# A gated convolution, attention keys and reciprocals held elsewhere in a hybrid decoder layer on eight cores

## The diff under test

The gated convolution's products are scaled, multiplied and tapped in the PSUM banks in which TensorE left them; only one gate and the running sum of taps lie in SBUF. The two scalings of the gate and the input become one with the squared factor. A head's keys are asked for in two halves with a semaphore each, and the query's low part, with its gate rows, moves from the transfers of the first scores to those of the second ones. The order of the requests for keys, values and wide operands changes. Four memsets move from GpSimd to VectorE. The reciprocals of the attention's sums and the negated maxima are written to PSUM. One weight slab fewer is split in `project` and one more in `attend`. In the last stage squares are added in pairs on VectorE ahead of the final sum on TensorE. Lines taken out of the class Conv are left out here.

```diff
+CONV_BANKS = (3, 4, 5, 3, 2, 4, 6)
...
-AHEAD = FIRST_CONV + EARLY_CONV + PLACES - 2
+AHEAD = FIRST_CONV + EARLY_CONV + 1
...
+    STEPS = TAPS + 1
+
+    def __init__(self, nc, m, k, psum):
+        self.nc, self.k, self.psum = nc, k, psum
+        self.c_gate = m.sb("c_gate", [P, W])
         self.mixed = m.sb("conv_mixed", [P, Q])
         self.w = m.sb("w_conv", [P, TAPS, KT])
         self.rstd = m.sb("rstd_own", [P, W])
+        self.rstd_sq = m.sb("rstd_own_squared", [P, W])
         self.scaled = m.sem("conv_scaled")
         self.step = m.sem("conv_step")
 
...
+    def bank(self, n):
+
+        return (KV_OUT + KT + n) % RING if n < EARLY_CONV else CONV_BANKS[n - EARLY_CONV]
+
+    def product(self, n):
+        return self.psum[:, self.bank(n), 0:W]
+
+    def scale(self, dve, n):
 
         i, part = n // 3, n % 3
...
+        v, bank = self.nc.vector, self.product(n)
+        if part == 0:
+            if i >= 1:
+                dve.wait_ge(self.scaled, 3 * i - 1)
+            v.tensor_tensor(self.c_gate[:, :], bank, self.rstd_sq[:, :], ALU.mult).then_inc(self.scaled, 1)
+        elif part == 1:
+            dve.wait_ge(self.scaled, 3 * i + 1)
+            v.tensor_tensor(bank, bank, self.c_gate[:, :], ALU.mult).then_inc(self.scaled, 1)
+        else:
+            gate = bank[:, HALO:W]
+            v.tensor_tensor(gate, gate, self.rstd[:, HALO:W], ALU.mult).then_inc(self.scaled, 1)
+
+    def convolve(self, dve, i, back):
         v, done = self.nc.vector, self.STEPS * i
...
+        dve.wait_ge(self.scaled, 3 * i + (3 if back == TAPS else 2))
+        if done + back > 0:
+            dve.wait_ge(self.step, done + back)
+        if back < TAPS:
+
+            weight = self.w[:, TAPS - 1 - back, i:i + 1]
+            seen = self.product(3 * i + 1)[:, HALO - back:HALO - back + Q]
+            if back == 0:
+                v.tensor_scalar(self.mixed[:, :], seen, weight, None, ALU.mult).then_inc(self.step, 1)
             else:
...
+                v.scalar_tensor_tensor(self.mixed[:, :], seen, weight, self.mixed[:, :], ALU.mult,
+                                       ALU.add).then_inc(self.step, 1)
+        else:
+            v.tensor_tensor(self.k["y"][:, i, :], self.product(3 * i + 2)[:, HALO:W], self.mixed[:, :],
+                            ALU.mult).then_inc(self.step, 1)
+
+    def released(self, pe, n):
+
+        i, part = n // 3, n % 3
+        if part == 0:
+            pe.wait_ge(self.scaled, n + 1)
+        else:
+            pe.wait_ge(self.step, self.STEPS * i + (TAPS if part == 1 else TAPS + 1))
+
+    def last_in(self, bank, end):
+
+        return max(n for n in range(end) if self.bank(n) == bank)
...
+                    if key[1] == 0:
+                        dve.wait_ge(rstd_copied, 2)
+                    conv.scale(dve, key[1])
+                    if key[1] % 3 == 2:
+                        for back in range(conv.STEPS):
+                            conv.convolve(dve, key[1] // 3, back)
...
+                    gate_lows()
                     dve.wait_ge(rstd_copied, 1)
-                    gate_lows()
+                    v.tensor_tensor(conv.rstd_sq[:, :], conv.rstd[:, :], conv.rstd[:, :],
+                                    ALU.mult).then_inc(rstd_copied, 1)
...
-    DIVIDE_SLOTS = (0, 2, 4)
+    DIVIDE_SLOTS = (1, 2, 3)
...
+        neg_max = psum[:, 7, SPREAD * P:SPREAD * P + SPREAD]
+        rden_ps = psum[:, 7, SPREAD * P + 8:SPREAD * P + 8 + THIRD]
...
+            def own_gates(h):
+                return d["gate_rows"][2:4, h:h + 1, SEQ - Q:SEQ].rearrange("r h t -> (r h) t")
+
+            def load_half(h, half):
+
+                s, rows, cols = h % KEYS, slice(HD * h, HD * (h + 1)), slice(SEQ // 2 * half, SEQ // 2 * (half + 1))
                 if h >= KEYS:
-                    sp.wait_ge(scored, GROUPS * (h - KEYS + 1))
-                f_own = d["gate_rows"][2:4, h:h + 1, SEQ - Q:SEQ].rearrange("r h t -> (r h) t")
-                f_key = d["gate_rows"][0:2, h:h + 1, :].rearrange("r h t -> (r h) t")
-                if h < KEYS:
-
-                    sp.dma_start(k_b[SHIFT:ONE_ROW, s, :].bitcast(F32), d["one_rows"]).then_inc(keys_loaded[s], DMA)
-                for to, src in ((halves(k_b[0:HD, s, :]), stored(d["k_hi"], rows)), (k_b[ONE_ROW:ROWS, s, :], f_key),
-                                (q_c[0:HD, s, :], d["q_hi"][rows, HALO:W]), (q_b[0:HD, s, :], d["q_lo"][rows, HALO:W]),
-                                (q_c[F_ROW:ONE_ROW, s, :], f_own), (q_b[F_ROW:ONE_ROW, s, :], f_own)):
-                    if src is f_own and h == 0:
+                    sp.wait_ge(scored, GROUPS * (h - KEYS) + GROUPS // 2 * (half + 1))
+                f_key = d["gate_rows"][0:2, h:h + 1, cols].rearrange("r h t -> (r h) t")
+                done = keys_loaded[half][s]
+                if half == 0:
+                    sp.dma_start(q_c[0:HD, s, :].bitcast(F32), d["q_hi"][rows, HALO:W]).then_inc(done, DMA)
+                sp.dma_start(k_b[0:HD, s, cols].bitcast(F32), d["k_hi"][half, rows, :]).then_inc(done, DMA)
+                sp.dma_start(k_b[ONE_ROW:ROWS, s, cols].bitcast(F32), f_key).then_inc(done, DMA)
+                if half == 0:
+                    if h < KEYS:
+                        sp.dma_start(k_b[SHIFT:ONE_ROW, s, :].bitcast(F32), d["one_rows"]).then_inc(done, DMA)
+                    if h == 0:
                         sp.wait_ge(ones_set, 2)
-                    sp.dma_start(to.bitcast(F32), src).then_inc(keys_loaded[s], DMA)
+                    sp.dma_start(q_c[F_ROW:ONE_ROW, s, :].bitcast(F32), own_gates(h)).then_inc(done, DMA)
 
             def load_wide(h):
                 s = h % 2
                 rows = slice(HD * h, HD * (h + 1))
                 if h >= 2:
                     sp.wait_ge(scored, GROUPS * (h - 1))
-                for to, src in ((q_a[0:HD, s, :], d["q_hi"][rows, HALO:W]), (q_a[HD:P, s, :], d["q_hi"][rows, HALO:W]),
-                                (halves(k_a[0:HD, s, :]), stored(d["k_hi"], rows)),
-                                (halves(k_a[HD:P, s, :]), stored(d["k_lo"], rows))):
+                for to, src in ((halves(k_a[0:HD, s, :]), stored(d["k_hi"], rows)),
+                                (halves(k_a[HD:P, s, :]), stored(d["k_lo"], rows)),
+                                (q_a[0:HD, s, :], d["q_hi"][rows, HALO:W]), (q_a[HD:P, s, :], d["q_hi"][rows, HALO:W]),
+                                (q_b[0:HD, h % KEYS, :], d["q_lo"][rows, HALO:W]),
+                                (q_b[F_ROW:ONE_ROW, h % KEYS, :], own_gates(h))):
...
-            load_keys(0)
-            load_keys(1)
+            load_half(0, 0)
+            load_half(0, 1)
+            load_half(1, 0)
+            load_half(1, 1)
             load_wide(0)
+            load_values(0)
             sp.dma_start(g_out[:, :], a["g_out"]).then_inc(gain_loaded, DMA)
-            load_values(0)
-            load_keys(2)
+            load_half(2, 0)
+            load_half(2, 1)
             load_wide(1)
             load_values(1)
             for n in range(FIRST_O, FIRST_O + RAW):
                 slabs.load(sp, KV_SLABS + n)
-            for h in range(2, HEADS):
-                if h == HEADS - 1:
+            for h in range(HEADS - 1):
+                if h + KEYS < HEADS:
+                    load_half(h + KEYS, 0)
+                if h >= 1:
+                    load_values(h + 1)
+                if h + KEYS < HEADS:
+                    load_half(h + KEYS, 1)
+                if h == HEADS - 3:
                     for n in own_slabs[-len(SLAB_SLOTS):]:
                         slabs.load(sp, KV_SLABS + n + RAW)
-                if h + 1 < HEADS:
-                    load_keys(h + 1)
-                load_wide(h)
-                load_values(h)
+                if h + 2 < HEADS:
+                    load_wide(h + 2)
...
-            g.memset(q_b[SHIFT:ROWS, :, :].bitcast(F32), 1.0)
-            g.memset(q_c[SHIFT:ROWS, :, :].bitcast(F32), 1.0).then_inc(ones_set, 1)
-            pool.wait_ge(ones_set, 1)
-            g.memset(q_c[SHIFT:F_ROW, :, :].bitcast(F32), 0.0).then_inc(ones_set, 1)
-            pool.wait_ge(ones_set, 2)
-            g.memset(shift[:, :, :].bitcast(F32), 0.0).then_inc(shift_zeroed, 1)
...
-                    pe.wait_ge(keys_loaded[s], DMA * (6 * (h // KEYS + 1) + 1))
+                    pe.wait_ge(keys_loaded[0][s], DMA * (4 * (h // KEYS + 1) + 1))
+                if g == GROUPS // 2:
+                    pe.wait_ge(keys_loaded[1][s], 2 * DMA * (h // KEYS + 1))
...
-            taps = []
+            taps = [(EARLY_CONV // 3, back) for back in range(TAPS)]
 
             def convolve_some(steps):
                 for _ in range(min(len(taps), steps)):
-                    i, step = taps.pop(0)
-                    conv.convolve(dve, i, [step])
+                    conv.convolve(dve, *taps.pop(0))
 
             def mix_conv(n):
-                if (EARLY_CONV + n) % 3 == 0:
```

(95 more changed lines are left out.)

## The computation

```python
h = rmsnorm(x, g_mix[l])
z = h @ w_in[l]
gb, gc, xc = z[..., :o1], z[..., o1:o2], z[..., o2:o3]
q, k, v = ...                      # 8 heads of 64
y_conv = gb * causal_dwconv(gc * xc, w_conv[l])          # 3 taps
log_f = jax.nn.log_sigmoid(f_logit + b_f[l])
y_attn = fox_attention(q, k, v, log_f)   # logits q.k/8 + F[t] - F[s], F = cumsum(log_f), causal
mix = concat([rmsnorm(y_conv, g_conv_out[l]), rmsnorm(y_attn, g_attn_out[l])])
x = x + mix @ w_o[l]
h = rmsnorm(x, g_ffn[l])
u = causal_dwconv(h @ w_up[l], w_ffn_conv[l])
a, g = u[..., :D_FF], u[..., D_FF:]
x = x + (jax.nn.silu(g) * a) @ w_down[l]
return rmsnorm(x, g_final)
```

## Where the time went without the edit

| what | before |
|---|---|
| median of 3 runs | 601.88 us (599.06 to 602.57) |
| the profiled execution's own time | 598.93 us |
| its span, slowest core (core 5) | 597.2 us |
| spans of the cores | 588.8 to 597.2 us |
| mean granted TensorE clock of the cores | 0.981 to 0.993 |
| TensorE matmul busy | 571.3 us (96%) |
| VectorE, ScalarE, GpSimd busy | 61%, 52%, 45% |

### One profiled run, no edit

One profiled execution on the slowest core, in us unless ns is written; L12 is line 12 of the kernel. 1 busy time (PEld: TensorE's weight loads), 2 busy tenths in 40 slices (PEclk: granted clock), 3 DMA queues, 4 the chain that ended last, 5 costly groups with the idle time before them and its releaser, 6 DMA issues. The chain is left out here.

```text
span 597.2 us, 10959 instructions; the slowest of 8 cores (588.8 to 597.2 us)
## 1 busy us (share of the span) xinstructions
PE 571.3 (96%) x4254; PEld 545.2 (91%) x4254; DVE 364.2 (61%) x599; ACT 307.7 (52%) x498; POOL 269.6 (45%) x165
## 2 busy tenths in 40 slices
PE   7999999999999987989979999999999999999995
PEld 6899899899998987988878999999999999999995
DVE  2885665365625655787887986587545455554553
ACT  4827144045142533077947688586555454545432
POOL 5341030030006977257535463788654655565401
PEclk9999999999999999999979999999999999999996
DMA  8575432532746798989968980583945554564001
GB/s 233 196 209 178 177 142 106 176 128 120 212 177 169 188 230 181 227 276 198 202 157 185 235 229 2 172 302 120 343 163 178 212 184 146 202 212 142 1 1 71
DMA packets 50684, 104.23 MB, mean 175 GB/s; under 512 B 5388, under 2 KB 25516, under 8 KB 50476
## 3 DMA queue, kind: packets, MB, share of 16 engines
q1 hardware_dynamic: 50344, 103.26, 58.3%
q10 hardware_dynamic: 288, 0.27, 0.1%
HBM read 84.32 MB, written 19.19 MB: 173 GB/s over the span
## 5 line engine op out<-in xcount | busy, mean ns | idle before, releaser
L206 POOL TENSOR_TENSOR w_lo<-w_raw,w_hi 128x1024 fp32r<-128x1024 f32 (+1 forms) x69 | 167.5, 2439 | 138.9 <-ACT w_hi L199 121.9
L199 ACT ACTIVATE w_hi<-w_raw 128x1024 fp32r<-128x1024 f32 (+1 forms) x72 | 75.5, 1057 | 56.6 <-PE psum L86 49.0
L84 PE MATMUL psum<-h_hi,w_hi 128*128 128x258 f32 x352 | 100.1, 284 | 0.0
L86 PE MATMUL psum<-h_hi,w_lo 128*128 128x258 f32 x352 | 99.7, 283 | 0.0
L85 PE MATMUL psum<-h_lo,w_hi 128*128 128x258 f32 x352 | 99.3, 282 | 0.0
L1050 POOL TENSOR_TENSOR p_lo<-p_sb,p_hi 128x516 fp32r<-128x516 f32 x37 | 49.1, 1333 | 55.3 <-ACT p_hi L1191 54.9
L84 PE MATMUL psum<-w_hi,x_hi 128*128 128x260 f32 x256 | 72.8, 284 | 0.0
L86 PE MATMUL psum<-w_hi,x_lo 128*128 128x260 f32 x256 | 72.4, 283 | 0.0
L85 PE MATMUL psum<-w_lo,x_hi 128*128 128x260 f32 x256 | 72.2, 282 | 0.0
L85 PEld LDWEIGHTS psum<-h_lo,w_hi 128*128 128x128 f32 x352 | 66.9, 190 | 0.0
L84 PEld LDWEIGHTS psum<-h_hi,w_hi 128*128 128x128 f32 x352 | 66.7, 189 | 0.0
(11 more groups left out here) (200 smaller groups left out, 1557.6 us busy)
## 6 DMA issues: line engine op xcount, KB each, us to landing
w_raw<-in_w_up SPq DMA_DIRECT2D x44, 512.0 KB, 5.3
dn_raw<-in_w_down SPq DMA_DIRECT2D x22, 512.0 KB, 3.8
v_d<-v_st SPq DMA_DIRECT2D x16, 512.0 KB, 2.9
w_raw<-in_w_own SPq DMA_DIRECT2D x16, 512.0 KB, 7.6
v_h<-v_d SPq DMA_DIRECT2D x8, 1024.0 KB, 9.7
x_raw<-in_x_chunks SPq DMA_DIRECT2D x15, 512.0 KB, 7.7
k_hi_d<-k_hi SPq DMA_DIRECT2D x16, 256.0 KB, 2.6
k_lo_d<-k_lo SPq DMA_DIRECT2D x16, 256.0 KB, 3.3
```

Source lines behind the costliest of these rows:

```text
L84: nc.tensor.matmul(out, l_hi, r_hi, start=start and n == 0, stop=False)
L86: last = nc.tensor.matmul(out, l_lo, r_hi, start=False, stop=stop and n == len(parts) - 1)
L199: self.nc.scalar.activation(hi, raw, ACT.Copy).then_inc(self.hi_ready, 1)
L206: self.nc.gpsimd.tensor_tensor(lo, raw, hi.bitcast(F32), ALU.subtract).then_inc(self.split, 1)
```

## On the chip

The kernel now needs 0.61% less time.

The changed kernel takes 595.69 us (median of 20 runs) where the kernel before takes 601.53 us in the same sets of runs. The ratio of the two is 0.9939 with a 95% interval of 0.9919 to 0.9958, which is 3.7 us less (2.5 to 4.9): within 1%, where 9.5 us less were forecast. The median of 601.53 us contains six runs of the kernel before in which the clock of one die or both was lower and the time longer; the ratio leaves them out, and 3.7 us is 0.61% of the some 600 us of the others.

What follows compares the result with a forecast made beforehand. TensorE, busy 96% of the span, was taken as the bound. Waits of 8 us plus 2.6 us of clock gave 10.6 us on the profiled core, 9.5 us kept for the other cores: 592.5 us, range 586 to 598.

Steps and rivals of the forecast that it cites:

- 5 of the 7.1 us of waiting for the running maximum: Attention: TensorE waits 7.1 us for VectorE's running maximum; PSUM operands for held VectorE instructions take off 5 us.
- strongest way to no gain: Attention: memsets on VectorE held, first key transfer no sooner, SBUF-only probability splits take over the stalls: 600 us.
- 1 of 1.9 us: Attention: TensorE waits 1.9 us for head 0's last key transfer; 1 us comes off.
- The clock: 2.6 us back: Attention: two stretches with waits lose 1.8 and 3.4 us to a lowered clock; half, 2.6 us, should come back.
- The shift: 1.5 of 2.1 us: Attention: TensorE waits 2.1 us for the shift; 1.5 us comes off.
- The start: about 1.5 us from the first key transfer and the stage's boundary: Attention's start: 1 us off the wait for head 0's last key transfer, 0.5 of 1.8 us off the boundary wait.
- The paired squares: about zero: Last stage: four small matmuls saved, a VectorE addition put in the final chain, about zero in all.

## Afterwards

### Why the prediction was wrong

The change made the kernel 3.7 us faster (ratio 0.9939, 0.9919 to 0.9958), where 9.5 us were forecast. The direction held; the outcome, within 1%, had been given a chance of 0.22. The main cause of the small gain is that TensorE's waits for VectorE's running maximum hardly shrank (6.9 to 6.4 us, mean of the eight cores), and that new waits for transfers came (0.3 to 1.9 us). What kept TensorE waiting in the changed kernel was a held split of the probabilities, which cost 4.1 us there, and late transfers, which cost 3.7 us, each with some 3 us either way. With both cut short the kernel ran 10.2 us below the changed one, 13.9 below the kernel before. The same cuts were not made in the kernel before, which had 1.8 us of its own for the maximum near 300 us, so not all of the 4.1 us is gain that the change gave back.

- **The step that failed first: 5 of the 7.1 us of waiting for the running maximum.** The slowest core waited 7.0 us, against 8.2 before with a row of 1.1 us that the forecast left out. Part of the mechanism was read rightly: VectorE instructions with all operands in SBUF are held while GpSimd splits beside them, and the same ones with an operand in PSUM are not. A tap that had taken 2.35 us took 0.49, and a product of 86 columns beside a GpSimd split took 0.24 us, but 1.14 to 1.16 on every core with its operand put back in SBUF. What it missed is that the splits of the probabilities kept all their operands in SBUF, and that GpSimd's train of three probability splits, a weight slab and a fourth split stayed where it was. The product of 4.18 us had been so long on two cores only; on the other six it took 0.64, and the split behind it had been held for 2.27 us, with 1.1 us of waiting. In the changed kernel the split was held for 2.8 to 4.1 us on every core, and TensorE waited 2.2 to 3.5 us near 300 us. Cutting seven eighths of GpSimd's three slab splits in this stage brought that split to at most 0.91 us, the mean wait there from 2.9 to 0.3 us, and the time 4.1 us down. Why it was held for longer than before is shown in part. It began 3.9 us after the start of GpSimd's train on every core, where on those six cores it had begun 4.5 us after; on four cores it ended as before, some 0.6 us behind the end of the slab split, and on the other four only 1.8 us behind it, after the fourth split. The change also moved the division behind this split. With the division's operands back in SBUF the split began at the same 3.9 us and was held for the same 2.8 to 4.1 us, so the earlier start doesn't come from the PSUM operand; no run moved the division's place alone, and that part of the cause stays open. The forecast's strongest way to no gain had these splits taking the stalls over, together with held memsets; the splits did, and the memsets did not.
- **What was left out: transfers.** The forecast took waits for transfers only off, 1 of 1.9 us. On the slowest cores TensorE came to head 3 some 4 us earlier, and in the windows from 260 to 280 and from 280 to 300 us the DMA engines were then full (shares of 1.03 and 1.04, where they had been 0.81 and 0.91). The waits for transfers beyond the stage's first 20 us rose from 0.3 to 1.9 us on average. With seven eighths of nine weight slab transfers left out, none were left and the time fell 3.7 us. Asking for the slabs later instead moved the waits to the values and gained nothing (0.9934), which points to the amount in this stretch and not to one badly placed request; only one other order was tried. The change's own order of requests is a second possible cause: on the slowest cores head 3's gate rows were asked for at 258.5 instead of 267.6 us, now right behind six slabs (246.3 to 256.8 us), and were still waited for until 270.1; head 7's, which now go with the second scores, were asked for at 341.0 instead of 330.0 us. No run put the old order back.
- **The clock: 2.6 us back.** It gave nothing back on average: the part lost to a lowered clock in the attention went from 3.4 to 4.3 us. At the start it came back (0.91 to 1.00 from 220 to 240 us), but on the slowest core each later wait of 1.4 to 3.5 us was followed by a stretch at 1.2 instead of 2.4 GHz (a mean of 0.91 over 20 us).
- **The shift: 1.5 of 2.1 us.** Right in kind, and larger: 2.2 us on average, all gone. With the reciprocals and the negated maxima put back to SBUF alone, the kernel took 3.1 us more and was level with the kernel before (0.9991), so these small tiles in PSUM carry nearly the whole measured gain, and what the rest of the change gained and lost almost cancels.
- **The start: about 1.5 us from the first key transfer and the stage's boundary, and part of the 5 us.** Right: the waits in the first 20 us fell from 5.5 to 2.3 us. Three of the memsets on VectorE took 0.70 us each, also the one that ran wholly beside a slab split of GpSimd, and the small fourth 0.23; none was held.
- **The paired squares: about zero.** Wrong by 1.3 us on every core. The additions lay beside matmuls that were still running, and four matmuls fewer shortened the final sum from 3.69 to 2.39 us.

The Trainium skill's page "SBUF — State Buffer", section "Who interferes with whom", says that only the port pair that VectorE shares with GpSimd causes contention and that it is an exclusive lock, that a VectorE instruction with two SBUF inputs contends with a GpSimd instruction that reads SBUF, and that with at most one SBUF input, outside the faster two-port modes, there is no contention. This trace agrees on the last: with one operand in PSUM the division's product took 0.24 us at 327.71 us while GpSimd was splitting from 327.45 to 328.74. The lock, as this trace shows it, can outlast one GpSimd instruction: the 4.08 us lasted through a slab split of 2.40 us and the probability split of 1.26 us behind it.

### What to carry to other kernels

When an instruction is held by a neighbouring engine, look for what else stands in the same queue under the same condition: freeing the one that was seen does not help while another meets the same train. Here only shortening the neighbour's train did (a mean wait of 2.9 to 0.3 us). Look at every core before a long wait is priced: the product of 4.18 us was held like that on two of eight. When a stage is pulled forward, check in the same windows whether its transfers can come earlier as well; a DMA share near one is a warning and not a proof, since the kernel before stood at 1.09 from 240 to 260 us on its slowest core and TensorE waited for no transfer there. Price each cause by cutting it short alone and then both, since either one can hide a part of the other.

### What the runs showed of the hardware

A held VectorE instruction can wait through several GpSimd instructions that follow one another without a pause: 4.08 us on four cores and 2.8 us on the other four for the same split of 0.69 us, in the same kernel. On the four cores with 2.8 us the held split ended 0.6 us after GpSimd's next split had begun, and that one took 1.72 to 1.73 us; on the other four it took 1.26 to 1.29. In the kernel before, a product of 86 columns was held for 4.2 us on two cores and took 0.64 on the other six. Which of the two came was not set by the program alone; what decides it between the cores was not tried.
